# Two passes over a weight block, and an earlier place for the weight split in the first attention

**Profile.** The page is one execution under the profiler, slowest core; times in us unless marked ns, Lnnn a source line. Parts: engine busy times, 40 slices in busy tenths (PEclk is TensorE's granted clock), DMA queues, the critical chain, the costliest instruction groups (busy, mean ns, idle before and its releaser), DMA issues.

```text
span 3356.7 us, 52992 instructions
## 1 busy us (share of the span) xinstructions
PE 3187.7 (95%) x18728; PEld 2784.9 (83%) x18728; DVE 2371.1 (71%) x3640; ACT 1675.3 (50%) x2184; POOL 13.5 (0%) x20
## 2 busy tenths in 40 slices
PE   8999999999999999899999999998779989999997
PEld 7888888888888999788888888886658768888876
DVE  6777885776787677777767757876556777666655
ACT  5654553554455466555445545544435554444443
POOL 1000000000000000000000000000000000000000
PEclk9999999999999999999999999998889999999998
DMA  5334555555554444455555555553224335444433
GB/s 200 114 114 175 188 188 187 187 182 182 192 193 178 173 170 167 157 188 188 178 185 188 188 188 188 187 194 135 97 76 156 146 135 179 173 162 175 173 141 124
DMA packets 83056, 561.37 MB, mean 167 GB/s; under 512 B 9728, under 2 KB 12800, under 8 KB 15872
## 3 DMA queue, kind: packets, MB, share of 16 engines
q1 hardware_dynamic: 82944, 559.87, 46.6%
HBM read 557.73 MB, written 2.10 MB: 167 GB/s over the span
## 4 chain that ended last, share of the span: by engine, by line
PE 70%; DVE 15%; ACT 5%; issue 5%; DMA 4%; DVEq 1%; ACTq 0%; SPq 0%
PE unit L278 43%; PE unit L279 22%; DVE w_tail L1017 6%; ACT w_head L686 2%; DVE prod L1023 1%; DMA raw<-in_lru_x 1%; DMA raw<-in_lru_y 1%; DMA raw<-in_wo 1%; ACT lo L693 1%; DMA raw<-in_lru_out 1%; PE o L341 1%; PE s L321 1%; PE unit L469 1%; PE tr L332 0%; DVE mx L1065 0%
## 5 line engine op out<-in xcount | busy, mean ns | idle before, releaser
L278 PE MATMUL unit<-h,w_head 128*128 128x512 f32 x5040 | 1805.6, 403 | 3.4 <-DVE prod L1023 2.3
L279 PE MATMUL unit<-h,w_tail 128*128 128x256 f32 x5040 | 1419.8, 282 | 0.0
L686 ACT ACTIVATE w_head<-raw 128x2048 fp32r<-128x2048 f32 (+1 forms) x540 | 1013.0, 1876 | 585.0 <-DMA raw<-in_up 189.9
L1017 DVE TENSOR_TENSOR w_tail<-raw,w_head 128x2048 fp32r<-128x2048 f32 (+1 forms) x540 | 1209.5, 2240 | 45.1 <-ACT w_head L686 35.0
L278 PEld LDWEIGHTS unit<-h,w_head 128*128 128x128 f32 x5040 | 957.8, 190 | 234.7 <-issue 8.3
L279 PEld LDWEIGHTS unit<-h,w_tail 128*128 128x128 f32 x5040 | 962.1, 191 | 2.3
L278 PE MATMUL unit<-act,w_head 128*128 128x512 f32 x2496 | 884.1, 400 | 9.3 <-DVE act L1034 5.8
L279 PE MATMUL unit<-act,w_tail 128*128 128x256 f32 x2496 | 702.2, 281 | 0.0
L1023 DVE TENSOR_TENSOR prod<-unit,lo 128x256 f32<-128x256 f32 x476 | 201.9, 424 | 679.3 <-ACT lo L693 674.6
L278 PEld LDWEIGHTS unit<-act,w_head 128*128 128x128 f32 x2496 | 472.3, 189 | 126.4 <-DVE act L1034 7.7
L279 PEld LDWEIGHTS unit<-act,w_tail 128*128 128x128 f32 x2496 | 474.6, 190 | 0.2
(11 more groups left out here) (204 smaller groups left out, 2097.9 us busy)
## 6 DMA issues: line engine op xcount, KB each, us to landing
raw<-in_up SPq DMA_DIRECT2D x192, 1024.0 KB, 4.8
raw<-in_down SPq DMA_DIRECT2D x96, 1024.0 KB, 4.8
raw<-in_odd SPq DMA_DIRECT2D x64, 1024.0 KB, 4.8
raw<-in_even_b SPq DMA_DIRECT2D x32, 1024.0 KB, 4.7
raw<-in_attn SPq DMA_DIRECT2D x24, 1024.0 KB, 4.8
raw<-in_wo SPq DMA_DIRECT2D x16, 1024.0 KB, 4.7
raw<-in_lru_x SPq DMA_DIRECT2D x16, 1024.0 KB, 4.8
raw<-in_lru_y SPq DMA_DIRECT2D x16, 1024.0 KB, 4.8
```

What stands on the lines that cost most here:

```text
L278: pe.matmul(bank[:, :], w_head[:, slot, at], src[:, k, :], start=k == 0, stop=False)
L279: last = pe.matmul(bank[:, 0:SEQ], w_tail[:, slot, at], src[:, k, 0:SEQ], start=False, stop=k == KT - 1)
L686: a.activation(w_head[:, slot, 0:width], raw[:, r, 0:width], ACT.Copy).then_inc(head_done, 1)
L1017: v.tensor_tensor(w_tail[:, slot, 0:width], raw[:, slot % 2, 0:width], w_head[:, slot, 0:width].bitcast(F32), ALU.subtract).then_inc(tail_ ...
```

**Timings so far.**

| what | value |
|---|---|
| median of 3 runs | 3363.81 us |
| the profiled execution's own time | 3358.61 us |
| its span | 3356.7 us |
| TensorE busy | 3187.7 us, 95% |
| VectorE busy | 2371.1 us, 71% |
| ScalarE busy | 1675.3 us, 50% |
| mean DMA rate | 167 GB/s |
| granted TensorE clock, mean | 0.98 |

**Task.**

```python
def sliding_window_attention(h, w_qkv, q_gain, k_gain, sinks, w_o):
    qkv = h @ w_qkv
    q, k, v = jnp.split(qkv, [N_Q_HEADS * HEAD_DIM, (N_Q_HEADS + N_KV_HEADS) * HEAD_DIM], axis=-1)
    q = rmsnorm(q.reshape(B, T, N_KV_HEADS, GROUP, HEAD_DIM), q_gain)
    k = rmsnorm(k.reshape(B, T, N_KV_HEADS, HEAD_DIM), k_gain)
    ...
    probs = jax.nn.softmax(jnp.concatenate([scores, sink], axis=-1), axis=-1)[..., :-1]
    out = jnp.einsum('bnhgqk,bnkhd->bnqhgd', probs.astype(vw.dtype), vw)
    return out.reshape(B, T, N_Q_HEADS * HEAD_DIM) @ w_o

def conv_ffn(h, w_up, conv_w, conv_b, w_down):
    u = causal_dwconv(h @ w_up, conv_w, conv_b)
    g, v = jnp.split(u, 2, axis=-1)
    return (jax.nn.gelu(g, approximate=True) * v) @ w_down
```

**Modification.** In `unit`, the 16 head matmuls run first, then the parts in the middle, then the wait for the tail, then the 16 tail matmuls. A unit with `ready` (the first of a stage) keeps the old order. In the first attention ScalarE's `split` moves from before the exponentials of a query tile to behind them and works on the next tile's unit (one is done ahead of the loop), and VectorE's `tail` moves from behind the scores' and the output's work to right behind `q_taken`.

```diff
--- before.py
+++ after.py
@@ -268,19 +268,35 @@
 
 
                 bank = unit_bank[slot % 2]
-                pe.wait_ge(tail_done, u + 1)
+
+                def by_head(k):
+                    pe.matmul(bank[:, :], w_head[:, slot, k * P:(k + 1) * P], src[:, k, :], start=k == 0, stop=False)
+
+                def by_tail(k):
+                    return pe.matmul(bank[:, 0:SEQ], w_tail[:, slot, k * P:(k + 1) * P], src[:, k, 0:SEQ],
+                                     start=False, stop=k == KT - 1)
+
+                pe.wait_ge(head_done, u + 1)
                 if not known(u) or u >= 2:
                     pe.wait_ge(bank_free, u - 1)
-                for k in range(KT):
-                    if ready and k in (0, KT - 2, KT - 1):
-                        pe.wait_ge(ready[0], ready[1] - (2 if k == 0 else KT - 1 - k))
-                    at = slice(k * P, (k + 1) * P)
-                    pe.matmul(bank[:, :], w_head[:, slot, at], src[:, k, :], start=k == 0, stop=False)
-                    last = pe.matmul(bank[:, 0:SEQ], w_tail[:, slot, at], src[:, k, 0:SEQ],
-                                     start=False, stop=k == KT - 1)
-                    if k == KT // 2:
-                        for part in middle:
-                            part()
+                if ready:
+                    pe.wait_ge(tail_done, u + 1)
+                    for k in range(KT):
+                        if k in (0, KT - 2, KT - 1):
+                            pe.wait_ge(ready[0], ready[1] - (2 if k == 0 else KT - 1 - k))
+                        by_head(k)
+                        last = by_tail(k)
+                        if k == KT // 2:
+                            for part in middle:
+                                part()
+                else:
+                    for k in range(KT):
+                        by_head(k)
+                    for part in middle:
+                        part()
+                    pe.wait_ge(tail_done, u + 1)
+                    for k in range(KT):
+                        last = by_tail(k)
                 last.then_inc(unit_done, 1)
 
             def token_norm(n):
@@ -804,15 +820,17 @@
                     a.wait_ge(o_mm, 2 * t)
                 a.activation(to, bank[:, 0:3 * P], ACT.Copy).then_inc(pt_done, 1)
 
+            split(BASE["attn"] + KV_UNITS + LEAD, KV_UNITS + LEAD)
             for t in range(Q_TILES):
                 q_square(t)
                 if t:
                     q_copy(t - 1, 1)
                 q_rooted(t)
-                g = KV_UNITS + t
-                split(BASE["attn"] + g + LEAD, g + LEAD)
                 q_exps(t, 0)
                 q_exps(t, 1)
+                if t + 1 < Q_TILES:
+                    g = KV_UNITS + t + 1
+                    split(BASE["attn"] + g + LEAD, g + LEAD)
                 q_copy(t, 0)
             q_copy(Q_TILES - 1, 1)
             a.wait_ge(o_mm, N_Q)
@@ -1213,13 +1231,13 @@
 
             for t in range(Q_TILES):
                 q_taken(t)
+                g = KV_UNITS + t
+                tail(BASE["attn"] + g + LEAD, g + LEAD)
                 q_normed(t)
                 q_front(t, 0)
                 q_front(t, 1)
                 if t:
                     attn_out(t - 1)
-                g = KV_UNITS + t
-                tail(BASE["attn"] + g + LEAD, g + LEAD)
                 q_back(t, 0)
                 q_back(t, 1)
             attn_out(Q_TILES - 1)
```

**Outcome.** Change in run time: -1.0%.

The changed kernel takes 3332.86 us (median of 4 runs, 3330.27 to 3343.10), the kernel before beside it 3366.05 us (4 runs). The ratio is 0.990 with a 95% interval of 0.9879 to 0.9922, so 33 us or 1.0% are gained.

What follows compares the result with a forecast made beforehand. The prediction took TensorE, busy 95% of the span, as the bound, with only idle time at waits to gain: 3363.8 - 11 - 2 = about 3351 us, range 3339 to 3364 us.

Steps and rivals of the forecast that it cites:

- The first attention: TensorE's 16 waits at the turn of the probabilities (line 430), 10.4 us, nearly all go: 10 to 12 us, taken as 11.
- The put-off wait for the tail: In `unit`, the passes relax the wait for the rest of a weight block; it costs 0.4 us, so gives nothing.
- I expect the same rate: Matmuls of `unit`: a 256-column one shows 283 ns behind another, 282 ns behind a 512-column one, so no change.
- The rival, that the passes proceed less well: Runs of equal-width matmuls cost 3 ns for each of some 7,500 pairs, 22 us, giving 3375 us; slower: 0.11.
- The later place of the small matmuls: Middle parts of units move half a us later; in the second block's attention shorter chains gain 0 to 5 us, taken as 2.

**Why the prediction was wrong.**

The gain has three causes of 9 to 13 us each, of which the prediction sized one. The other two belong to the two passes, and they took the time below the range. With the first attention's part left out the kernel took 3344.2 us in place of 3330.9 us, so this part is worth 13 us. With it alone the kernel took 3351.3 us, so the two passes are worth 20 us on top. Of these 20 us, about 9 come from the steady rate of plain units, those with no small matmuls in them (3351.3 to 3342.8 us when only such units run in two passes), and about 12 from the later place of the small matmuls inside a unit, most of it in the second block's first two stages (3342.8 to 3330.9 us when all units do, and 3344.4 us when these small matmuls alone are put back to an earlier place).

These sizes are rough. The 3342.8 and 3344.4 us come from another chip, where the kernel before took 3368.5 us in place of 3371.0 us; counted from there, the steady rate is worth 6 us, and the step from passes in plain units only to passes in all units 14 us. And the parts don't add up: 13 + 20 is the 33 us of the first measurement, but the same whole change lay 40 us below the kernel before measured beside these runs, the first attention's part alone 20 us, the two passes alone 27 us. Why the parts do more alone than on top of each other isn't known; the 26 runs of the kernel before spread over 15 us.

**The first attention, forecast at 10 to 12 us: right in mechanism, a little small.** The prediction read that VectorE's rest of the weights stands ahead of the scaling that TensorE waits for, 16 times for 0.65 us, and that it fits where VectorE waits for a root. The waits are all gone, and the period from one query tile to the next fell from 9.64 to 8.78 us, 0.86 us in each of 16. The 0.2 us above the wait fit the pipeline: idle time is counted from the modelled end of the last matmul, while without a wait the next one starts before that end. That is argued from the overlap in the rows, not isolated by a run.

**The put-off wait for the tail is worth nothing: right, on a row that doesn't say it.** The 0.4 us that the prediction read for "these units" stand at line 515, a matmul of the recurrent layer that the change leaves alone; the matmuls of `unit` show no wait for the tail at all. With that wait put back ahead of all matmuls the kernel took 3329.3 us, the same as the change.

**"I expect the same rate": wrong, by about 9 us.** This step took mean durations of single matmuls (283 and 282 ns) for a rate. They are durations in a pipeline and rose to 289 ns while the stream got faster. Starts were to be compared, over more than one stage: a feed-forward unit whose 512- and 256-column matmuls alternate took 5.55 us in some stages and 5.65 us in others, and 5.57 us in two passes. The traces of the kernel before and of the first attention's part alone had the two rates in different stages, with one and the same program on TensorE, so a single stage says nothing. The rival, that the passes proceed less well, would have been right against the 5.55 us stages alone; its sum of 3375 us is 2 us too high by its own terms (3351 + 22). The traced execution of before was a good one (3358.6 us where the other runs lay at 3361 to 3376 us), which may have made the slower rate look rarer than it is; how often it comes in the runs without a trace is not known.

**The later place of the small matmuls, "0 to 5 us, taken as 2": right in direction, mis-sized about sixfold.** The prediction counted half a us less of work behind the small matmuls, on chains through the end of a unit, and nothing for the clock. With only these small matmuls put back from behind all 16 head matmuls to behind 13 of them, the kernel took 3344.4 us in place of 3330.9 us. The prediction looked at the wait of the probabilities' transposes at line 332, but the one that matters is another. The fourth unit of each group of four has a rotation in it, a small matmul on a query that has to wait for VectorE and starts 6.8 us behind ScalarE's copy out of the unit before, in every trace. A TensorE that comes later to it idles less and has less of the unit left behind it. In one pair of executions it idled 4.4 us with the small matmuls after nine of 16 pairs, and the rest of the unit ran at 1.2 GHz; it idled 3.3 us with them behind all heads, and the rest ran at 2.4 GHz. The unit took 12.5 us and 9.4 us. The page before did show the loss: its row of the clock falls to 0.8 in the slices of this stage. The Trainium skill says in "TensorE: Matmul & The Clock Gate", section "What's actually happening", that the gate has two states, half and full rate, set by how busy TensorE has been. The traces agree on the two levels: the stretch behind the 4.4 us of idle time has 0.50, that behind the 3.3 us has 1.00.

That the kept clock is the larger share of this gain is read from traces and not isolated by a run, and this part of the gain is not steady. In the traced execution of the change that took 3343.1 us the rest of these units ran at 0.50 to 0.59 all five times, once behind only 2.9 us of idle time; the units took 10.9 to 11.5 us and the two stages 222.5 us together. The kernel before had 222.9 us in its traced execution, where two of its five units kept the full clock. A later execution of the change had 9.4 us and 214.2 us, and one that waits for the tail first 9.4 us and 212.8 us.

**What to carry to other kernels.**

Where an engine reaches a wait whose end another engine fixes, put its independent work before the wait and leave little behind: here 1280 to 1536 more columns of the same matmuls before a wait rather than after it gave about 12 us, and TensorE kept its full clock behind 14 of 20 such waits in place of 2 of 20. Read a rate from the distance of starts over several stages and never from the durations of overlapped instructions. And before a change is sized from one trace, compare that execution's time with the spread of the others.

**What the runs showed of the hardware.**

An alternating stream of 512- and 256-column float32r matmuls into one bank has two rates at the same granted clock of 1.00, 5.55 and 5.65 us for 16 pairs. A whole stage keeps one of them, two executions with one TensorE program (the rest of the kernel differed in the first attention alone) had different ones in six of ten plain stages, and in passes of one width the stream took 5.57 us in every plain feed-forward stage of six traces. What chooses the rate of the alternating stream stays open; it wasn't tried.

Behind an idle time in the middle of a unit TensorE went on at either level of its clock. In eight traces with five such places each, all 17 idle times of 3.56 to 4.52 us were followed by a low clock (0.50 to 0.68 over the rest of the unit), and of the 23 of 2.85 to 3.54 us 7 were followed by a low clock and 16 by 1.00. What decides between them isn't shown.

The passes give 229 ns for a 512-column matmul and 119 ns for a 256-column one. The Trainium skill, "TensorE: Matmul & The Clock Gate", section "Back-to-back issue gap", states for an isolated matmul at full clock a gap of its columns over 2.4 GHz and 2.5 ns more; worked out from this, an estimate is 216 and 109 ns. The trace has 10 to 13 ns more for each in this stream of weight loads and matmuls, and the measured values stand.
